# Asking for an expert step's own gate and up weights when the foreign ones of the step ahead are in

### What does this kernel compute?

```python
gates = jnp.einsum('nke,nk->ne', jax.nn.one_hot(eid, N_EXPERTS), w)     # two experts of a token
gu = jnp.einsum('nd,edf->nef', hf, w_gu)                                # w_gu (16, 2048, 512)
hid = jax.nn.silu(gu[..., :D_EXPERT]) * gu[..., D_EXPERT:] * gates[..., None]
y = jnp.einsum('nef,efd->nd', hid, w_dn)                                # w_dn (16, 256, 2048)
```

### What was edited?

SyncE, which before waited only until the ring slot was free, now waits also until the foreign gather of the step ahead of it (step j-1, same half) has landed, and then asks for its own half. The count 16 * j of the semaphore is reached when the foreign halves of steps 0 to j-1 are in. What is loaded, where to and how it is used stays the same.

```diff
@@ -3496,6 +3496,7 @@
         for j in range(NE):
             for half in range(2 if j >= 2 else 0):
                 eng.wait_ge(R.ring_used, gu_done(j - 2) - 1 + half)
+                eng.wait_ge(s[f"gg_in{half}"], 16 * j)
                 sl = 2 * (j % 2) + half
                 eng.dma_start(R.ring[:, sl, :, :], w_gu[j].rearrange("(p t) c -> p t c", p=P)[:, 8 * half:8 * half + 8, :]).then_inc(R.ring_full[sl], 16)
             if j >= 2:
```

### Where does the old version spend its time?

The page is one execution under the profiler, slowest core; times in us unless marked ns, Lnnn a source line. Parts: engine busy times, 40 slices in busy tenths (PEclk is TensorE's granted clock), DMA queues, the critical chain, the costliest instruction groups (busy, mean ns, idle before and its releaser), DMA issues. The chain is left out here.

```text
span 2506.9 us, 44531 instructions
## 1 busy us (share of the span) xinstructions
PE 2239.7 (89%) x17636; PEld 1511.1 (60%) x17636; DVE 1219.7 (49%) x2504; ACT 563.3 (22%) x1527; POOL 481.8 (19%) x726
## 2 busy tenths in 40 slices
PE   6779999999999995988889589998999679999997
PEld 2268888888888893655555455554444444444443
DVE  1087666666665661334342488761251533334346
ACT  1012212222122221445332566660010100000000
POOL 1111111112131113650000245550000021121210
PEclk9789999999999996999898899999999779999999
DMA  9958867877677878796884797638554388898973
GB/s 346 373 192 294 295 228 276 296 280 262 239 263 285 290 280 307 269 306 230 304 314 164 189 327 265 231 127 282 212 201 167 118 317 317 315 336 319 341 274 137
DMA packets 212304, 662.19 MB, mean 264 GB/s; under 512 B 38893, under 2 KB 104445, under 8 KB 183164
## 3 DMA queue, kind: packets, MB, share of 16 engines
q1 hardware_dynamic: 174340, 497.71, 56.4%
q0 software_dynamic: 34736, 151.67, 17.0%
q10 hardware_dynamic: 3024, 9.96, 1.1%
HBM read 708.43 MB, written 160.91 MB: 347 GB/s over the span
## 5 line engine op out<-in xcount | busy, mean ns | idle before, releaser
L640 PE MATMUL bank<-weights,even_pages 128*128 128x194 f32 (+1 forms) x2560 | 441.2, 328 | 0.1
L640 PEld LDWEIGHTS bank<-weights,even_pages 128*128 128x128 f32 x2560 | 421.7, 190 | 23.1 <-issue 23.1
L640 PE MATMUL bank<-weights 128*128 128x194 f32 (+1 forms) x1360 | 250.9, 334 | 16.3 <-PEq L251 11.0
L640 PEld LDWEIGHTS bank<-weights 128*128 128x128 f32 x1360 | 227.7, 192 | 48.2 <-issue 43.6
L3601 PE MATMUL bank<-weights,arena 128*64 128x512 f32 x512 | 233.6, 611 | 19.0 <-DMA weights<-in_w_gate_up,gidx 18.2
L2770 PE MATMUL bank<-weights 128*128 128x512 f32 x512 | 228.0, 606 | 9.3 <-DMA weights<-in_w_o 9.3
L3602 PE MATMUL bank<-weights,arena 128*64 x512 | 233.6, 611 | 0.0
L2770 PEld LDWEIGHTS bank<-weights 128*128 128x128 f32 x512 | 98.6, 194 | 131.5 <-issue 131.5
L778 DVE TENSOR_TENSOR weights<-weights 128x776 f32<-128x776 f32 (+1 forms) x70 | 67.6, 966 | 192.1 <-PE bank L640 192.1
L3601 PEld LDWEIGHTS bank<-weights,arena 128*64 128x64 f32 x512 | 70.1, 141 | 139.8 <-issue 124.4
L1471 POOL TENSOR_SCALAR weights<-weights,np_coef,gate 128x128 f32<-128x128 f32 (+3 forms) x192 | 114.3, 608 | 79.4 <-DVE np_coef L1335 79.3
(11 more groups left out here) (540 smaller groups left out, 3603.0 us busy)
## 6 DMA issues: line engine op xcount, KB each, us to landing
weights<-in_w_gate_up SPq DMA_DIRECT2D x32, 2048.0 KB, 9.9
weights<-in_w_in SPq DMA_DIRECT2D x36, 1552.0 KB, 15.2
out<-in_cache_dil POOLq DMA_DIRECT2D x20, 2044.0 KB, 13.5
weights<-in_w_ada SPq DMA_DIRECT2D x16, 2048.0 KB, 18.9
bias_s<-in_w_ada SPq DMA_DIRECT2D x32, 1024.0 KB, 7.4
ada<-in_w_ada SPq DMA_DIRECT2D x32, 1024.0 KB, 7.3
weights<-in_w_o SPq DMA_DIRECT2D x16, 2048.0 KB, 9.3
arena<-in_w_down SPq DMA_DIRECT2D x16, 2048.0 KB, 9.2
```

The source lines that it names most:

```text
L640: last = pe.matmul(bank[g % 2][BANK[x]][:, 0:quarter(it)], l[:, k, :], r[:, k, :], start=(x < 3 and k == 0), stop=(k == 3), skip_group_che ...
```

### How long did it take before?

| quantity | value |
|---|---|
| time, median of 3 (lowest, highest) | 2504.2 us (2501.57, 2514.16) |
| profiled execution, its time and span | 2508.68 us, 2506.9 us |
| TensorE busy | 2239.7 us (89%) |
| VectorE busy | 1219.7 us (49%) |
| ScalarE busy | 563.3 us (22%) |
| GpSimd busy | 481.8 us (19%) |
| mean granted TensorE clock | 0.943 |
| DMA moved | 662.19 MB, mean 264 GB/s |

### What happened to the run time?

The edit saved 0.59% of the run time.

| | before | after |
|---|---|---|
| time, median of 17 runs (lowest, highest) | 2504.78 us (2499.8, 2514.16) | 2490.73 us (2483.99, 2499.39) |
| ratio, 95% interval | | 0.9941 [0.9931, 0.9951] |
| span of the profiled execution | 2506.9 us | 2487.8 us |
| mean granted TensorE clock | 0.943 | 0.944 |
| bytes moved by DMA | 662.19 MB | 662.19 MB |

The kernel became 14.05 us faster, 0.6%. The two profiled executions differ by 19.1 us, and not all of that is the change: the first gate/up matmul starts at 2025.18 us before and at 2020.58 us after, so 4.6 us come from stages that the change doesn't touch. A profile is one execution; the medians are what the change is worth.

What follows compares the result with a forecast made beforehand. TensorE was taken to set the expert stage's pace, stopped only by foreign gate/up waits. Late waits 4, early waits 10 and restarts 1 sum to 15 us, giving 2489 us, range 2481 to 2500.

Steps and rivals of the forecast that it cites:

- the gather asked for at 2127.07 us: Expert stage: a foreign gather landing after 17.09 us, cited as slowed by own weights sent out at the same moments.
- the late waits: Expert stage, after 2150 us: five TensorE waits for the foreign half, 0.8 us each, expected to go, 4.0 us.
- The early waits: Expert stage, up to 2150 us: three TensorE waits for the foreign half, 14.3 us, of which about 10 should go.
- The slow restarts: After long waits, matmuls run at 1.06 us instead of 0.59 us for some five pairs; fewer stalls give 1 to 2 us.
- The saturated start: First 50 us of the expert stage, DMA engines busy 0.96 of the time at 2030 to 2080 us; part of backlog stays.
- The other side: Saturated first 50 us: held-back own and queued down weights land late, stop steps 1 to 3, 10 to 15 us net; slower 0.06.
- Holding back half 1 too: Own weights in the expert stage: half 1 is held back as well as the 2 MB, about 5 us, moved behind the gather.
- more than 20 us: Slack left to the deferred own weights in the expert stage, so they should make no wait.

### Why the prediction came out right

**The cause.** A step's own weights come over SyncE's queue and are read a whole step later; its foreign weights, those of a second expert whose rows share the tile, are asked for by GpSimd at the same moment and are read first. The main cause of the gain is that the own gate/up halves stopped sharing the DMA engines with the foreign gather that TensorE needs first. With the own halves cut to an eighth of their bytes, and asked for as early as before, TensorE's waits for foreign weights fell from 18.2 us to 1.1 us; with the change, which moves all the bytes and only later, they fell to 6.4 us.

The Trainium skill, in "DMA: Bandwidth & Descriptors", section "Queues, rings and completion order", says that each DMA engine goes round-robin between the queues that have work for it, a packet at a time. The trace of before agrees in kind. From 2050 to 2068 us both queues moved rows of 16 KB, and they had about as many packets and as much of the time:

```profile
q0 software_dynamic: 268, 3.92, 50.9%
q1 hardware_dynamic: 262, 3.82, 49.7%
```

From 2044 to 2048 us GpSimd's queue (q0) moved rows of 8 KB, and at as many packets it had half as much of the time as SyncE's (q1):

```profile
q1 hardware_dynamic: 71, 1.15, 66.9%
q0 software_dynamic: 70, 0.57, 33.8%
```

In the full stretch of before, from 2036 to 2063 us, SyncE's queue had 64.4% of the time and GpSimd's 36.2%; after, from 2032 to 2059 us, the shares were 38.8% and 61.8%. So a request that isn't urgent takes a share from an urgent one for as long as both are queued, and the remedy is to ask later.

**What was late.** The prediction took own weights and foreign gathers for transfers that compete, with the gather asked for at 2127.07 us (17.09 us to land) as one of its cases. The traces show that only step 1 has foreign weights: GpSimd's queue has packets of 16 KB, the size of their rows, only from 2048.9 to 2075.6 us in the kernel before (384 packets, 6.29 MB: one expert's gate/up and down weights). From step 2 on the foreign gathers move nothing, and they were late all the same. In the kernel before, the empty half 0 of each of the steps 3 to 14 landed within 0.2 us of an own half: in the six steps where TensorE waited it was the own half 1, in the six others the own half 0. After the change that half of each of the steps 4 to 14 lands 0.2 us behind the gather of rows ahead of it on its own queue. Step 4 as an example:

| asked for, landed (us) | before | after |
|---|---|---|
| gather of rows, GpSimd | 2123.16, 2139.66 | 2108.32, 2122.64 |
| foreign half 0, empty, GpSimd | 2127.07, 2144.17 | 2112.24, 2122.82 |
| own half 1, SyncE | 2134.43, 2143.99 | held until the foreign half was in |

So the wait on the own halves was the right remedy for the late waits too, but not as a competition of two transfers of weights. The prices of these waits were read from the trace, so the sum did not suffer. Why a gather that moves nothing lands with a later request on another queue is not shown.

**The sum.** It was 15 us, and 14.05 us were measured. That it came so close is partly luck: the terms were off in ways that nearly cancelled. What each gave is read from one profile before and one after:

- The late waits (predicted 4.0 us) gave 6.8 us. Six waits of 0.7 to 0.9 us went, one of which was counted with the early ones, and each cost 1.13 us from step to step: a step that ended in such a wait took 25.0 to 25.2 us, and after the change 24.1 us. What a row of waits gives is idle time by modelled ends, and the steps show that the whole cost is higher.
- The early waits (predicted 10 of 14.3 us) gave about 6.4 us of idle time: 9.9 + 3.6 us before, 6.4 + 0.7 us after, the last one for the foreign down weights. The wait at step 1 was removed, and a part of it came back at step 2, since the same bytes still have to pass in these 50 us at a DMA share of 0.96.
- The slow restarts (predicted 1 to 2 us, 1 us in the sum) gave 3.2 us: from its first matmul to the transposes behind it, gate/up half 0 of steps 1 and 2 took 9.83 and 9.86 us before, and 7.13 and 9.32 us after.
- Not in the sum: 2.5 us given back at the end, where a wait of 3.1 us instead of 2.3 us was followed by matmuls at a granted clock of 0.68 (5.37 us for eight, before 3.67 us at 1.00). Whether that belongs to the change is open: with the wait kept for steps 3 to 15 alone, which gained 13.9 us in the stage, the same eight took 3.67 us.

**Where the gain sits.** The saturated start, steps 0 to 2, was said to hold most of it (11 of the 15 us). By steps it does (10.2 of 17.0 us), but not by what was deferred there: with the own halves of step 2 alone held back, the kernel took 2502.09 us (ratio 0.9985, interval [0.9967, 1.0002]), because step 1's wait moved to step 2 and grew to 12.17 us. With those of steps 3 to 15 alone it took 2494.2 us (0.995 [0.9932, 0.9968]), most of the gain. In the start the gain needs the own halves of step 3 out of the way of step 2's foreign gather: it took 28.79 us to land with the own halves of step 2 alone held back, 22.92 us after the change and 10.64 us with those of steps 3 to 15 alone.

**The other side.** The fear that the held-back own weights would themselves be late and cost 10 to 15 us did not come true: no wait of TensorE after the change names them. The first own half of step 3 was asked for at 2077.89 us, landed 10.8 us later and was read from 2104.31 us on (2020.58 + 83.73). That left 15.7 us, the least of all steps, where more than 20 us had been forecast.

**Which half.** Holding back half 1 too was counted on, but with half 0 alone held the kernel took 2491.66 us (0.9942 [0.9922, 0.9962]), the same: SyncE issues both in order, and all the waits stood ahead of half 0.

### What carries over to other kernels?

When two streams of loads share the DMA engines and one is asked for a whole step ahead, look at which of them the matmuls wait for, and hold the other one back until the urgent one has landed; it needs slack for that, here 26 us for a landing of 10.8 us. Look at what an urgent request lands with, and not only at its own bytes: here most of the late gathers were empty. Check the stretch in which the engines are full by itself: there, deferring the own halves of one step only moved the wait on to the next step, and it took the deferral in the following steps to win. A wait that SyncE makes also holds back all that it issues behind it, so here one wait per step was enough.

### What did the runs show of the hardware?

A gather that moves no bytes can still be late. GpSimd's whole queue moved 1.52 MB from 2127 to 2145 us in the kernel before, less than one foreign half of 2 MB, with 436 packets under 512 B; the empty half asked for at 2127.07 us had landed only 17.09 us later. The scatter and the gather of rows ahead of it on its queue were in 4.5 us earlier; it landed 0.2 us behind an own half on SyncE's queue, which moved 4.46 MB beside it. At best, after the change, such a gather was in after 2.1 us. Here the DMA rows of that stretch:

```profile
DMA packets 895, 6.00 MB, mean 333 GB/s; under 512 B 436, under 2 KB 436, under 8 KB 436
q1 hardware_dynamic: 313, 4.46, 64.6%
q0 software_dynamic: 580, 1.52, 21.3%
```

TensorE restarted slowly behind the long waits and at full speed behind a short one. The wait of 1.86 us ahead of step 1 (own halves of step 2 alone held back) was followed by a matmul of 0.61 us, and gate/up half 0 took 7.13 us; behind the 3.56 us at step 2 of the kernel before the half took 9.86 us; behind the 6.39 us at step 2 after the change the matmuls took 1.06 us, at a granted clock of 0.50 (1.2 GHz) from 2078 to 2082 us, and the half took 9.32 us. The timelines of the first and the last:

```profile
2055.33 0.61 PE L3603 MATMUL bank<-weights,arena 128*64 128x512 f32 x1 [1.86 <-DMA weights<-in_w_gate_up,gidx]
```

```profile
2077.97 1.09 PE L3602 MATMUL bank<-weights,arena 128*64 128x512 f32 x1 [6.39 <-DMA weights<-in_w_gate_up,gidx]
...
2078.85 1.06 PE L3602 MATMUL bank<-weights,arena 128*64 128x512 f32 x1
```
